# Meta block moved from last to first of the row blocks in a hybrid attention, convolution and state-space layer on Trainium2

## Chip, cores and metric

The kernel runs on the 8 cores of one Trainium2 chip, two dies of four cores. Each core computes 128 tokens of the output and works alone: there is no exchange between cores. The time is that of the slowest core, in device microseconds (us). TensorE (PE in the profile) multiplies, with its weight loads shown apart as PEld; VectorE is DVE, ScalarE is ACT, GpSimd is POOL, and SyncE (SP) issues all transfers from one queue, in order.

## What is computed

One layer on 1,040 rows: 16 learned meta tokens followed by 1,024 tokens, each of 1,024 channels.

```python
h = concat([meta, x])
u = rmsnorm(h, norm_w)                  # x * rsqrt(mean(x*x) + eps) * norm_w
proj = einsum('bld,de->ble', u, w_in)   # 7184 columns: q, k, v, gates, conv, z, xbc, dt
y = concat([diff_attention(q, k, v) * silu(g), short_conv(...) * silu(g), ssd(z, xbc, dt)])
h = h + einsum('ble,ed->bld', y, w_out)
return rmsnorm(h, final_norm_w)[:, N_META:]
```

Everything is float32. The kernel splits each factor into a rounded high part and the rest (hi and lo), and adds three products: hi by hi, hi by lo, lo by hi.

## The kernel before

Each core has the rows up to the end of its own 128 tokens, zeros in front, so that all cores run one program on 1,040 rows: a block 0 of 16 rows (columns 0 to 15, the meta block) and blocks 1 to 8 of 128 rows. A plan in Python (`plan`) writes one list of steps, and every engine walks it and runs its own share of each step; semaphores tie the engines together.

The opening does this for each row block, in the order of `X_ORDER`: `x_load` (SP, 512 KB, or 64 KB for block 0), `x_square` (ACT, sum of squares), `x_mean` (POOL, two small operations), `x_scale` (DVE, row scale times norm weight), `x_turn` (PE, eight transposes into PSUM), `x_high` (ACT, the rounded part into `u_hi`) and `x_low` (DVE, the rest into `u_lo`). Against every block, PE runs the first weight unit, V0 (256 columns): `project` is the eight hi-by-hi matmuls (L1399), then comes the `x_turn` of the next block, and `project_rest` is the eight hi-by-lo (L1404) and eight lo-by-hi (L1407) matmuls. The first block has its own form (L1389, L1392, L1395), so that it can begin on half of the weights. `split` makes hi (ACT, L720) and lo (DVE, L938) of one raw weight chunk; V0 consists of chunks 0 and 1.

Here `X_ORDER` is (1, 2, ..., 8, 0): the meta block comes last. Its product is short. u's hi and lo stand side by side as 48 columns of weights in `u_meta`, and 16 matmuls (L1377, L1378) give it. The index `a` of a step is the place in this order, not the block. A buffer of `x_buf` is shared by places 0 and 5 and 8, 1 and 6, 2 and 7, and a load waits for the turn of the place that had the buffer.

`norm_w` arrives as one row. PE spreads it over the partitions with a matmul against ones (L1283), DVE copies both halves out (`norm_rows`, L942), and all `x_scale` steps read it. `keep_busy` issues matmuls with no use for their result (L1277, each seen as two in the trace): `BUSY` = (3, 5, 4) of them ahead of the norm row, ahead of the first turn, and behind the first turn.

The steps ahead of the loop, in order, on all engines: `norm_rows`; for places 0 and 1 square, mean, scale, turn; high and low of place 0; splits 0 and 1; square and mean of place 2; high of 1; scale of 2; low of 1; the loads of places 5 and 6. After the loop comes unit V1 (272 columns, L1413 to L1415) against the same blocks, then all other units.

Of the kernel before, what the change touches and what calls it, by code (L numbers as in the profile page):

```python
# [20 lines left out]
ALU = mybir.AluOpType  # L21
# [5 lines left out]
D = 1024  # L27
# [42 lines left out]
BUSY = (3, 5, 4)  # L70
# [6 lines left out]
X_ORDER = (1, 2, 3, 4, 5, 6, 7, 8, 0)  # L77
# [323 lines left out]
def build(nc, seq, real, row_params, par_cols, w_chunks, w_wide, norm_w, w_out, attn_lambda, final_norm_w, out):  # L401
    w_out_rows = w_out.rearrange("a k n -> (a k) n")

    with ExitStack() as ctx:
# [105 lines left out]
        real_s = convs[:, 0:OWN0]  # L510

# [14 lines left out]
        x_in = [sem(f"x_in{n}") for n in range(XBUFS)]  # L526
        norm_in, norm_pe, norm_ok, x_n_first = (sem(n) for n in ("norm_in", "norm_pe", "norm_ok", "x_n_first"))
# [82 lines left out]
        def _(eng):  # L610
            for step, a in STEPS:
# [22 lines left out]
                elif step == "x_load":  # L634
                    n = rows_of(X_ORDER[a])
                    ca, cb = token_cols(X_ORDER[a])
                    if x_before(a) is not None:

                        eng.wait_ge(x_tr, x_before(a) + 1)
                    eng.dma_start(x_buf[X_HOME[a]][0:n, :], seq[ca:cb, :]).then_inc(x_in[X_HOME[a]], 16)  # L640
                elif step == "norm_load":
                    eng.dma_start(norm_row[0:1, :], norm_w).then_inc(norm_in, 16)
                elif step == "params_load":
                    eng.dma_start(par[:, :], par_cols).then_inc(params_in, 16)
                    eng.dma_start(row_par, row_params).then_inc(params_in, 16)
                    eng.dma_start(lam_in, attn_lambda).then_inc(params_in, 16)
                elif step == "real_load":
                    eng.dma_start(real_s, real[0, :].partition_broadcast(P)).then_inc(real_in, 16)
                elif step == "late_load":


                    eng.wait_ge(o_ok, 1)
                    eng.wait_ge(yc_lo_ok, 1)
                    eng.wait_ge(c_ok, 1)
                    eng.dma_start(h_res[:, :], seq[OWN0:L, :]).then_inc(h_in, 16)
                    eng.dma_start(w_fin, final_norm_w.partition_broadcast(P)).then_inc(fin_in, 16)
                elif step == "finish":
                    for n in range(2):
                        eng.wait_ge(f_ok[n], 1)
                        eng.dma_start(out[:, n * HALF:(n + 1) * HALF], w_fin[:, n * HALF:(n + 1) * HALF]).then_inc(out_st, 16)  # L660
                    eng.wait_ge(out_st, 32)
# [249 lines left out]
        def _(eng):  # L911
# [17 lines left out]
            for step, a in STEPS:  # L929
# [9 lines left out]
                elif step == "norm_rows":  # L939
                    for n in range(2):  # L940
                        eng.wait_ge(norm_pe, n + 1)
                        eng.tensor_copy(norm_row[:, n * HALF:(n + 1) * HALF], norm_ps[n]).then_inc(norm_ok, 1)  # L942
                elif step == "x_scale":
# [4 lines left out]
                    if a == 0:  # L948

                        eng.wait_ge(norm_ok, 2)  # L950
                        eng.scalar_tensor_tensor(x[:, 0:HALF], x[:, 0:HALF], rs[:, 0:1], norm_row[:, 0:HALF], ALU.mult, ALU.mult).then_inc(x_n_first, 1)
                        at = slice(HALF, D)
                    eng.scalar_tensor_tensor(x[:, at], x[:, at], rs[0:n, a:a + 1], norm_row[0:n, at], ALU.mult, ALU.mult).then_inc(x_n, 1)
# [76 lines left out]
                elif step == "evac":  # L1030
# [3 lines left out]
                    if kind == "V" and X_ORDER[part] == 0:  # L1034

                        r = META
# [10 lines left out]
                    elif kind == "V" and n == 1:  # L1047
                        b = X_ORDER[part]
                        r = rows_of(b)
                        if part == 0:  # L1050
                            eng.wait_ge(params_in, 48)
# [221 lines left out]
        def _(eng):  # L1273
# [15 lines left out]
            keep_busy(BUSY[1], ident)  # L1289
            for step, a in STEPS:  # L1290
# [8 lines left out]
                if step == "x_turn":  # L1299
                    n = rows_of(X_ORDER[a])  # L1300
                    if a == 0:
                        eng.wait_ge(x_n_first, 1)
                    else:
                        eng.wait_ge(x_n, a + 1)
                    for k in range(KD):
                        if a == 0 and k == HK:
                            eng.wait_ge(x_n, 1)
                        ins = turn(u_ps[a % 2][:, k * P:k * P + n], x_buf[X_HOME[a]][0:n, k * P:(k + 1) * P], n)
                    ins.then_inc(x_tr, 1)
                    if a == 0:  # L1310
                        keep_busy(BUSY[2], ident)
# [17 lines left out]
                elif step in ("project", "project_rest"):  # L1329
# [29 lines left out]
                    else:  # L1359
# [9 lines left out]
                        if kind == "V" and b == 0:  # L1369

                            if step == "project" and n == 0:
                                continue
                            eng.wait_ge(freed["s"], at // 2 + 1)
                            for k in range(KD):
                                if k % HK == 0:
                                    eng.wait_ge(unit_lo, 2 * u + k // HK + 1 if u > 0 else 2)
# [6 lines left out]
                        if (kind, n, part) == ("V", 0, 0):  # L1383

                            for half in range(2):
                                ks = range(half * HK, (half + 1) * HK)
                                eng.wait_ge(unit_hi, half + 1)
# [5 lines left out]
                            eng.wait_ge(unit_lo, 2)  # L1393
# [201 lines left out]
```

## Time and profile before

| | |
|---|---|
| median of 3 runs | 404.62 us (404.54 to 405.01) |
| profiled execution, time | 404.57 us |
| its span, slowest core | 402.8 us (cores 402.4 to 402.8) |
| PE busy | 392.5 us, 97% |
| DVE busy | 287.4 us, 71% |
| ACT busy | 200.4 us, 50% |
| mean transfer rate | 111 GB/s |

The difference of 1.8 us between the time and the span lies outside the first and last instruction. PE is busy in nearly every slice of the span. A busy PE is not a PE at its peak, since matmuls overlap; the chain that ended last gives the pace of one matmul.

### The profile page before, as it was taken

The page shows a single profiled execution, that of the slowest core. Times are in us where ns is not written, and L with a number is a line of the kernel's source. Part 1 is how long each engine was busy: PE and PEld are TensorE (multiplying, and loading weights), DVE is VectorE, ACT ScalarE, POOL GpSimd, SP SyncE. Part 2 cuts the span into 40 slices and gives each one's busy share as a digit, 9 for nine tenths or more (in the row PEclk, how much of TensorE's full clock was granted, in tenths as well). Part 3 has the DMA queues.
Part 4 walks back from the last instruction along what each step waited for, and adds up shares of the span by engine and source line. Part 5 has one row for each costly group of instructions (what it writes and reads, how often), then busy time and mean ns, then how long its engine had stood idle before and what let it go on. Part 6 is the DMA issues. An engine that isn't in the chain of part 4 may idle for free.

```text
span 402.8 us, 6756 instructions; the slowest of 8 cores (402.4 to 402.8 us)
## 1 busy us (share of the span) xinstructions
PE 392.5 (97%) x2652; PEld 376.1 (93%) x2652; DVE 287.4 (71%) x514; ACT 200.4 (50%) x361; POOL 14.2 (4%) x40
## 2 busy tenths in 40 slices
PE   8999999999999999999999999999999999999992
PEld 6999999998999999999999999999999999998771
DVE  2867523697768939687877965688656995789784
ACT  3766421673546346543555624373445644563662
POOL 3221000000000000000100000000000000000010
PEclk9999999999999999999999999999999999999997
DMA  7952470570333505361110510114110431528951
GB/s 201 310 183 60 121 188 2 153 213 28 129 106 104 159 2 158 124 188 55 49 57 2 156 55 0 54 40 131 39 54 1 142 120 54 161 85 254 312 128 53
DMA packets 12595, 44.63 MB, mean 111 GB/s; under 512 B 1666, under 2 KB 1667, under 8 KB 12564
## 3 DMA queue, kind: packets, MB, share of 16 engines
q1 hardware_dynamic: 12564, 44.21, 36.7%
q8 instruction: 21, 0.34, 0.3%
q14 instruction: 10, 0.08, 0.1%
HBM read 43.68 MB, written 0.52 MB: 110 GB/s over the span
## 4 chain that ended last, share of the span: by engine, by line
PE 90%; DVE 4%; issue 4%; ACT 1%; POOL 0%; POOLq 0%; ACTq 0%
PE ps L1341 15%; PE ps L1343 15%; PE ps L1342 15%; PE ps L1287 6%; PE ps L1413 4%; PE ps L1415 4%; PE ps L1414 4%; PE ps L1496 3%; PE ps L1355 3%; PE ps L1448 2%; PE ps L1404 2%; PE ps L1399 2%; PE ps L1407 2%; DVE n_lo L938 1%; PE ps L1277 1%
## 5 line engine op out<-in xcount | busy, mean ns | idle before, releaser
L1341 PE MATMUL ps<-u_hl,t_hi 128*128 128x346 f32 (+1 forms) x384 | 125.4, 327 | 0.7 <-DVE convs L1077 0.6
L1343 PE MATMUL ps<-u_hl,t_lo 128*128 128x346 f32 (+1 forms) x384 | 123.5, 321 | 0.0
L1342 PE MATMUL ps<-u_hl,t_hi 128*128 128x346 f32 (+1 forms) x384 | 123.2, 321 | 0.0
L1341 PEld LDWEIGHTS ps<-u_hl,t_hi 128*128 128x128 f32 x384 | 72.2, 188 | 1.6 <-DVE convs L1077 0.8
L1342 PEld LDWEIGHTS ps<-u_hl,t_hi 128*128 128x128 f32 x384 | 72.2, 188 | 0.3
L1343 PEld LDWEIGHTS ps<-u_hl,t_lo 128*128 128x128 f32 x384 | 72.2, 188 | 0.0
L1156 DVE SCALAR_TENSOR_TENSOR region<-region,par 128x346 f32<-128x346 f32 (+1 forms) x108 | 62.3, 577 | 8.9 <-ACT region L858 6.2
L938 DVE TENSOR_TENSOR n_lo<-raw_w,n_hi 128x1024 fp32r<-128x1024 f32 (+1 forms) x48 | 57.8, 1223 | 8.5 <-ACT n_hi L720 8.4
L808 ACT COPY region<-ps 128x346 f32<-128x346 f32 (+1 forms) x36 | 16.2, 450 | 70.8 <-PE ps L1343 70.8
L720 ACT CAST n_hi<-raw_w 128x1024 fp32r<-128x1024 f32 (+1 forms) x48 | 49.2, 1051 | 4.0 <-PE ps L1539 2.2
L1413 PE MATMUL ps<-n_hi,u_hl 128*128 128x256 f32 (+1 forms) x160 | 45.8, 286 | 0.4 <-DVE n_lo L938 0.4
L1415 PE MATMUL ps<-n_hi,u_hl 128*128 128x256 f32 (+1 forms) x160 | 45.7, 285 | 0.0
L1414 PE MATMUL ps<-n_lo,u_hl 128*128 128x256 f32 (+1 forms) x160 | 45.5, 284 | 0.0
L1413 PEld LDWEIGHTS ps<-n_hi,u_hl 128*128 128x128 f32 x160 | 30.3, 190 | 1.0 <-issue 0.8
L1414 PEld LDWEIGHTS ps<-n_lo,u_hl 128*128 128x128 f32 x160 | 30.1, 188 | 0.0
L1415 PEld LDWEIGHTS ps<-n_hi,u_hl 128*128 128x128 f32 x160 | 30.1, 188 | 0.0
L858 ACT ACTIVATE region<-region,par 128x346 f32<-128x346 f32 (+1 forms) x36 | 24.4, 678 | 10.1 <-PE ps L1287 7.3
L1287 PE MATMUL ps<-ident,region 128*128 128x128 f32 (+2 forms) x212 | 28.2, 278 | 0.0
L1287 PEld LDWEIGHTS ps<-ident,region 128*128 128x128 f32 (+2 forms) x212 | 24.0, 141 | 2.0 <-issue 1.0
L1355 PE MATMUL ps<-u_hl,n_hi 128*128 128x264 f32 x96 | 23.6, 330 | 0.0
L686 POOL TENSOR_TENSOR small<-small 128x1 f32<-128x1 f32 (+2 forms) x15 | 9.6, 640 | 357.1 <-DVE small L1241 189.8
L935 DVE TENSOR_TENSOR t_lo<-raw_w,t_hi 128x1024 fp32r<-128x1024 f32 x16 | 19.5, 1220 | 2.9 <-ACT t_hi L720 2.9
(236 smaller groups left out, 587.4 us busy)
## 6 DMA issues: line engine op xcount, KB each, us to landing
raw_w<-w_chunks SPq DMA_DIRECT2D x54, 512.0 KB, 4.4
region<-seq SPq DMA_DIRECT2D x8, 512.0 KB, 10.2
region<-in_w_out SPq DMA_DIRECT2D x8, 512.0 KB, 6.3
raw_w<-in_w_out SPq DMA_DIRECT2D x8, 512.0 KB, 5.6
raw_w<-w_wide SPq DMA_DIRECT2D x2, 544.0 KB, 14.2
gates<-seq SPq DMA_DIRECT2D x1, 512.0 KB, 10.2
convs<-in_final_norm_w SPq DMA_DIRECT2D x1, 512.0 KB, 11.0
out<-convs SPq DMA_DIRECT2D x2, 256.0 KB, 2.5
```

The source lines that it names most:

```text
L720: eng.copy(hi, raw).then_inc(tile_hi if which == "tile" else unit_hi, 1)
L858: eng.activation(dst, raws[i % 2][:, 3 + ca:3 + cb], ACT.Identity, bias=par[:, R_CB + col:R_CB + col + 1], scale=par[:, R_CW + 48 + col:R_ ...
L938: eng.tensor_tensor(lo, raw, hi.bitcast(F32), ALU.subtract).then_inc(unit_lo, 1)
L1156: ins = eng.scalar_tensor_tensor(dst, raws[i % 2][:, j + ca:j + cb], par[:, R_CW + 16 * j + col:R_CW + 16 * j + col + 1], dst, ALU.mult, A ...
L1287: return eng.transpose(dst, src, ident[0:n, 0:n])
L1341: eng.matmul(dst[:, 0:cb - ca], hi, u_hi[:, k, ca:cb], start=k == 0, stop=False)
L1342: eng.matmul(dst[:, 0:cb - ca], hi, u_lo[:, k, ca:cb], start=False, stop=False)
L1343: ins = eng.matmul(dst[:, 0:cb - ca], lo, u_hi[:, k, ca:cb], start=False, stop=k == KD - 1)
L1355: ins = eng.matmul(dst[:, 0:2 * OC].rearrange("p (s n) -> p s n", s=2), hi[:, k, :], u_hl[:, :, k, cols], start=k == 0, stop=k == KD - 1)
L1413: eng.matmul(dst[0:r, 0:w], u_hi[:, k, ca:cb], hi[:, k, :], start=k == 0, stop=False)
L1414: eng.matmul(dst[0:r, 0:w], u_hi[:, k, ca:cb], lo[:, k, :], start=False, stop=False)
L1415: ins = eng.matmul(dst[0:r, 0:w], u_lo[:, k, ca:cb], hi[:, k, :], start=False, stop=k == KD - 1)
```

## The change

The meta block becomes the first of the row blocks. Its norm weight no longer comes from the row that PE spreads, but from a second transfer of `norm_w`, repeated over 16 partitions. The load order becomes: norm row, block 0, norm rows for block 0, block 1, chunks 0 and 1, blocks 2 to 5, chunks 2 and 3, parameters. Both splits of V0 stand ahead of the high part of block 1. `BUSY` becomes (3, 3, 2), of which none stands ahead of the first turn: three stand behind the first turn and two behind the second. The special form for half weights goes to block 1 (without a wait for weights), and the meta block's V0 product gets a form that waits for hi and lo of each half of the weights.

```diff
-BUSY = (3, 5, 4)
+BUSY = (3, 3, 2)
...
-X_ORDER = (1, 2, 3, 4, 5, 6, 7, 8, 0)
+X_ORDER = (0, 1, 2, 3, 4, 5, 6, 7, 8)
...
-    for name, arg in (("norm_load", 0), ("x_load", 0), ("x_load", 1), ("load", 0), ("load", 1), ("x_load", 2), ("x_load", 3),
-                      ("x_load", 4), ("load", 2), ("load", 3), ("params_load", 0)):
+    for name, arg in (("norm_load", 0), ("x_load", 0), ("norm_load", 1), ("x_load", 1), ("load", 0), ("load", 1), ("x_load", 2),
+                      ("x_load", 3), ("x_load", 4), ("x_load", 5), ("load", 2), ("load", 3), ("params_load", 0)):
...
-    s.add("norm_rows", 0)
     for a in (0, 1):
+        s.add("norm_rows", a)
         s.add("x_square", a)
...
     s.add("split", 0)
     s.add("split", 1)
     s.split = 2
+    s.add("x_high", 1)
+    s.add("x_low", 1)
     s.add("x_square", 2)
     s.add("x_mean", 2)
-    s.add("x_high", 1)
     s.add("x_scale", 2)
-    s.add("x_low", 1)
-    s.add("x_load", 5)
     s.add("x_load", 6)
...
+        norm_meta = convs[0:META, 0:D]
...
-                    eng.dma_start(norm_row[0:1, :], norm_w).then_inc(norm_in, 16)
+                    if a == 0:
+                        eng.dma_start(norm_row[0:1, :], norm_w).then_inc(norm_in, 16)
+                    else:
+                        eng.dma_start(norm_meta, norm_w.partition_broadcast(META)).then_inc(norm_meta_in, 16)
...
-                    if a == 0:
+                    if X_ORDER[a] == 0:
+                        eng.wait_ge(norm_meta_in, 16)
+                    by = norm_meta if X_ORDER[a] == 0 else norm_row[0:n, :]
+                    if a == 1:
...
-            keep_busy(BUSY[1], ident)
...
-                    if a == 0:
-                        keep_busy(BUSY[2], ident)
+                    if a < 2:
+                        keep_busy(BUSY[1 + a], ident)
...
-                            if step == "project" and n == 0:
+                            eng.wait_ge(freed["s"], at // 2 + 1)
+                            if n == 0:
+                                for half in range(2):
+                                    ks = range(half * HK, (half + 1) * HK)
+                                    eng.wait_ge(unit_hi, half + 1)
+                                    for k in ks:
+                                        eng.matmul(dst[0:META_M, 0:w], u_meta[:, k, :], hi[:, k, :], start=k == 0, stop=False)
+                                    eng.wait_ge(unit_lo, half + 1)
+                                    for k in ks:
+                                        ins = eng.matmul(dst[0:META_M, 0:w], u_meta[:, k, :], lo[:, k, :], start=False, stop=k == KD - 1)
+                                ins.then_inc(done, 1)
                                 continue
...
-                        if (kind, n, part) == ("V", 0, 0):
+                        if (kind, n, part) == ("V", 0, 1) and step == "project":
...
-                                eng.wait_ge(unit_hi, half + 1)
...
-                            eng.wait_ge(unit_lo, 2)
+                            continue
+                        elif (kind, n, part) == ("V", 0, 1):
```

## Rows read from the trace of the kernel before

**Rows 1.** The page: busy time of PE, and the chain that ended last by engine

```profile
PE 392.5 (97%) x2652; PEld 376.1 (93%) x2652; DVE 287.4 (71%) x514; ACT 200.4 (50%) x361; POOL 14.2 (4%) x40
PE 90%; DVE 4%; issue 4%; ACT 1%; POOL 0%; POOLq 0%; ACTq 0%
```

**Rows 2.** All waits of PE, core 1: us in total, times, longest

```profile
PE ps L1277 <- POOL ones L668: 1.1, 1, 1.1
PE ps L1341 <- DVE convs L1077: 0.6, 1, 0.6
```

**Rows 3.** Chain of core 1 in its first 46 us: start, us, what

```profile
6.43 2.43 PE ps L1277 x10
8.87 1.79 PE ps L1287 x8
10.66 1.71 PE ps L1277 x8
...
16.54 0.93 PE ps L1399 x8
17.47 1.02 PE ps L1287 x8
...
39.88 0.59 PE ps L1287 x8
40.48 1.13 PE ps L1404 x8
41.61 0.95 PE ps L1407 x8
42.56 0.12 PE ps L1377
...
44.38 0.12 PE ps L1413
```

**Rows 4.** Chain of core 0 in its first 46 us

```profile
11.62 1.22 DVE u_hl L962
12.85 2.28 DVE n_lo L938 x2
15.17 1.21 PE ps L1395 x8
```

**Rows 5.** Timeline of core 1, issue and first block: start, us, engine, line, what

```profile
1.19 0.82 SPq L640 DMA_DIRECT2D region<-seq  x2
...
5.71 1.06 ACT L726 ACTIVATE z_tok<-region 128x1024 f32<-128x1024 f32 x1 [3.44 <-DMA region<-seq]
...
7.89 0.75 DVE L951 SCALAR_TENSOR_TENSOR region<-region,small,gates 128x512 f32<-128x512 f32 x1 [0.72 <-POOL small L686]
...
8.55 0.74 DVE L953 SCALAR_TENSOR_TENSOR region<-region,small,gates 128x512 f32<-128x512 f32 x1
...
11.60 2.00 ACT L720 CAST n_hi<-raw_w 128x1024 fp32r<-128x1024 f32 x2
```

**Rows 6.** Transfers of core 1 issued around 1.6, 2.1 and 2.5 us: us to landing

```profile
region<-seq SPq DMA_DIRECT2D x1, 512.0 KB, 6.9
...
raw_w<-w_chunks SPq DMA_DIRECT2D x1, 512.0 KB, 7.7
...
raw_w<-w_chunks SPq DMA_DIRECT2D x1, 512.0 KB, 8.8
```

**Rows 7.** Transfers of core 1 issued from 28 to 34 us

```profile
raw_w<-w_chunks SPq DMA_DIRECT2D x1, 512.0 KB, 4.6
region<-seq SPq DMA_DIRECT2D x1, 64.0 KB, 2.5
```

**Rows 8.** Timeline of core 1, the meta block's low part

```profile
41.64 0.17 DVE L959 MEMSET q_flat<- 128x128 f32 x1
41.73 0.23 DVE L960 TENSOR_TENSOR q_flat<-ps,q_flat 128x128 fp32r<-128x128 f32 x1
41.87 0.28 DVE L962 TENSOR_TENSOR u_hl<-ps,u_hl 128x128 fp32r<-128x128 f32 x1
```

**Rows 9.** PE timeline of core 3, which got its fast clock early

```profile
8.66 1.54 PE L1287 MATMUL ps<-ident,region 128*128 128x128 f32 x8
10.04 1.06 PE L1277 MATMUL ps<-ident 128*128 128x128 f32 x8
```

**Rows 10.** PE timeline of core 2, late fast clock

```profile
8.66 1.91 PE L1287 MATMUL ps<-ident,region 128*128 128x128 f32 x8
10.37 1.90 PE L1277 MATMUL ps<-ident 128*128 128x128 f32 x8
12.08 1.07 PE L1287 MATMUL ps<-ident,region 128*128 128x128 f32 x8
```

More of the change, by code:

```diff
@@ L526, in build @@
         x_in = [sem(f"x_in{n}") for n in range(XBUFS)]
+        norm_meta_in = sem("norm_meta_in")
         norm_in, norm_pe, norm_ok, x_n_first = (sem(n) for n in ("norm_in", "norm_pe", "norm_ok", "x_n_first"))
@@ L647, in _ @@
                 elif step == "real_load":
+                    eng.wait_ge(x_n, 1)
                     eng.dma_start(real_s, real[0, :].partition_broadcast(P)).then_inc(real_in, 16)
@@ L939, in _ @@
                 elif step == "norm_rows":
-                    for n in range(2):
-                        eng.wait_ge(norm_pe, n + 1)
-                        eng.tensor_copy(norm_row[:, n * HALF:(n + 1) * HALF], norm_ps[n]).then_inc(norm_ok, 1)
+                    eng.wait_ge(norm_pe, a + 1)
+                    eng.tensor_copy(norm_row[:, a * HALF:(a + 1) * HALF], norm_ps[a]).then_inc(norm_ok, 1)
                 elif step == "x_scale":
@@ L1034, in _ @@
                     if kind == "V" and X_ORDER[part] == 0:
+                        if n == 1:
+                            eng.wait_ge(params_in, 48)
                         r = META
@@ L1049, in _ @@
                         r = rows_of(b)
-                        if part == 0:
-                            eng.wait_ge(params_in, 48)
                         eng.wait_ge(v_ok, part + 1)
@@ L1300, in _ @@
                     n = rows_of(X_ORDER[a])
-                    if a == 0:
+                    if a == 1:
                         eng.wait_ge(x_n_first, 1)
@@ L1305, in _ @@
                     for k in range(KD):
-                        if a == 0 and k == HK:
-                            eng.wait_ge(x_n, 1)
+                        if a == 1 and k == HK:
+                            eng.wait_ge(x_n, 2)
                         ins = turn(u_ps[a % 2][:, k * P:k * P + n], x_buf[X_HOME[a]][0:n, k * P:(k + 1) * P], n)
                     ins.then_inc(x_tr, 1)
-                    if a == 0:
-                        keep_busy(BUSY[2], ident)
+                    if a < 2:
+                        keep_busy(BUSY[1 + a], ident)
                 elif step == "lam_out":
@@ L1369, in _ @@
                         if kind == "V" and b == 0:
-                            if step == "project" and n == 0:
+                            eng.wait_ge(freed["s"], at // 2 + 1)
[9 more added lines that the diff above has]
+                                ins.then_inc(done, 1)
                                 continue
-                            eng.wait_ge(freed["s"], at // 2 + 1)
                             for k in range(KD):
                                 if k % HK == 0:
-                                    eng.wait_ge(unit_lo, 2 * u + k // HK + 1 if u > 0 else 2)
+                                    eng.wait_ge(unit_lo, 2 * u + k // HK + 1)
                                 eng.matmul(dst[0:META_M, 0:w], u_meta[:, k, :], hi[:, k, :], start=k == 0, stop=False)
```

4 lines of the change are left out of this document (2 added, 2 removed).

## The prediction

> **What bounds the kernel now.** I read the page first: PE is busy 97% of the span and is 90% of the chain that ended last [rows 1]. Then all waits of PE: the longest in 402.8 us is 1.1 us at the very start, the next 0.6 us [rows 2]. So a change that only reorders can gain in one place alone, the first 16 us, where PE is busy with work that has no use. There I read the chain of the first 46 us. On core 1, the slowest, PE runs ten and then eight matmuls of keep_busy from 6.43 to 12.37 us around the first turn, and reaches the first regular block (L1399) at 16.54; from there nothing but matmuls follows, up to unit V1 (L1413) at 44.38 [rows 3]. On core 0 the chain leaves PE: low part of the first block from 11.62, both low parts of the weights from 12.85, and PE's third product at 15.17 [rows 4]. DVE is what the opening waits for, and DVE's chain hangs on the landing of the first block: landing 5.7, scale at 7.89 and 8.55 until 9.29 [rows 5]. After 16.5 us only PE counts.
>
> So the sum has two terms: when the first regular block can start, and how much PE work stands between that and V1. What follows V1 is the same work in nearly the same slots, and a shift of V1 should reach the end whole.
>
> **Work behind the start.** From L1399 of the second block (16.54) to V1 (44.38) PE needs 27.84 us: seven full blocks, six full turns, and the meta block's turn 0.59, its product 44.38 - 42.56 = 1.82, and 0.19 by which the L1404 group beside it (1.13) is longer than a group of eight else (0.93, 0.95) [rows 3]. The meta block is then gone from this stretch: 27.84 - 2.60 = 25.24 us, counted from L1399 of block 2 in the new order.
>
> **When it can start.** Step by step, core 1.
> - SP: two short transfers go ahead of block 1. Two block loads took 0.82 us to issue [rows 5], so 0.41 each: block 1 is issued at 1.19 + 0.82 = 2.01, chunks 0 and 1 at about 2.4 and 2.9. Issue to landing was 4.5 us for the first large transfer (1.19 to 5.7) [rows 5], 6.9 for the second, 7.7 and 8.8 for the next [rows 6]. Taken by place in the queue: block 1 lands at 6.5 (before 5.7), chunk 0 at 9.3, chunk 1 at 10.6, block 2 near 12.2. The price of the two short transfers is this 0.8 us.
> - Meta block: 64 KB took 2.5 us [rows 7], so it is here at 3.7. Landing to scale takes 7.89 - 5.71 = 2.2 us [rows 5]; scale from 5.9 to 7.2 (1.27 for 16 rows, as for 128), turn from 7.2. The 16 rows of norm weight are of the same size and issued 0.4 later, so by 4.1 to 4.5: hidden. If they took as long as a large one (4.5), 6.1, it would still be no more than 0.2.
> - DVE: the second copy of the norm row lies between both scales (7.2 to 7.9) and is hidden, as is the first. Scale of block 1: 6.5 + 2.2 = 8.7, until 10.1 (1.4 as 7.89 to 9.29). Then low of the meta block 0.5 [rows 8], both weight lows 2.3 [rows 4], low of block 1 1.3: until 14.3. ACT runs beside it: casts of the chunks (2.0 for two [rows 5]) at 9.3 and 10.6 to 11.6, high of block 1 to 12.65, square of block 2 to 13.7.
> - PE: eight short turns from 7.2 to about 8.2; six matmuls at the slow pace of 1.71 / 8 = 0.214 [rows 3] make 1.3, to 9.5; turn of block 1 1.7, to 11.3; four more, to 12.15; then the 16 meta matmuls, at 0.117 (1.82 / 16 is 0.114 [rows 3]) as the weight parts come, the last four behind 13.0: to 13.6. Block 1: four, then the wait for its low part at 14.3, then 12 at 0.118: 15.7.
> - Block 2: square ends at 13.7, the row scale is there at 14.8, DVE's scale ends at 16.1, turn to 17.05, rest of block 1 (8 matmuls, 0.95) to 18.0, and L1399 of block 2 at 18.1. Block 2's landing (12.2) is half a us ahead of ACT's square (12.65), so the transfer isn't the bound here.
>
> V1 starts at 18.1 + 25.24 = 43.35 against 44.38: **a gain of 1.0 us** where nothing else happens. It is less than the 2.6 us of meta work taken from the dense stretch: the rest is paid back because one more full block (block 1 to 2) stands behind a DVE chain that begins 0.8 us later.
>
> **The clock.** The matmuls of keep_busy show two levels: eight take 1.06 on core 3 from 10.04 [rows 9], while the same eight take 1.90 on core 2 from 10.37 [rows 10]. These are the 2.4 and the 1.2 GHz level. Core 3 rose in its first turn (8 in 1.54 [rows 9] where core 2 has 1.91 [rows 10]), core 2 near 12.1 and core 1 in its second turn, which begins at 12.37 and takes 1.08 where the first took 1.79 [rows 3]. What both did before it was full-size matmuls without a gap since 6.43 [rows 3]. So the rise came 3.2 to 6.2 us after 6.43; the one-row matmuls of the norm and the ones before brought none. In the new order the ten matmuls ahead of the turn are gone, PE has a gap from 6.4 to 7.2, then eight turns of 16 rows, and dense full-size work from 8.2 only: rise at 11.4 to 14.4 by the same lag (an estimate). Before 12.15 this costs nothing, since DVE is late. On a core that rises at 14.4, the meta matmuls run at 0.214: (14.4 - 12.15) / 0.214 = 10.5 done, 5.5 left, end 15.05, block 1 to 16.9, turn 17.8, rest 18.8: V1 at 44.0, a gain of 0.35. The slowest core counts, and it was a late riser before, too. Between 1.0 and 0.35 I take 0.7, nearer the middle since late rise and late landing need not meet: 404.57 - 0.7 = **403.9 us**. The profiled execution (404.57) and the median (404.62) agree within 0.05.
>
> The Trainium skill (TensorE: Matmul & The Clock Gate, section Part 4: PE-mode transpose) says that transposes don't count as activity for the clock gate the way matmuls do, and its section Why this matters for your kernels asks for TensorE to be kept busy without a break. By that rule the two turns of the new opening would not help, and the rise would come behind block 1's product. The trace of core 3 speaks against the first half of it: the pace rose while turns were running.
>
> **Other edits.** The load of place 8 is now a full block of 512 KB that waits for the turn of place 5, as before the 64 KB. That turn ends near 27.3; 4.6 us [rows 7] gives 31.9, and its square is due at 33.2. If it takes 6.9 as in a full queue [rows 6], it is 1 us late, and the turn of block 8 has about 1 us of room: nothing to 0.2 us. Load of place 5 waits for the meta turn (8.2) and holds back only V1's weights and the parameters, which nothing reads before V1 is near. The wait of `real_load` for the first scale is long over. In V1 the meta block comes first: its product needs V1's last low part only after 8 matmuls, and the splits are one full block further ahead. No price.
>
> **Rivals.**
> - *Late landing of the small transfers.* The first transfers may be as slow as a large one: meta at 5.7 instead of 3.7. Scale then ends at 9.2, the copy of the norm row at 9.9, block 1's scale at 11.3: 1.2 late, gain 1.0 - 1.2 = -0.2, 404.8. Against it: 64 KB in 2.5 [rows 7].
> - *The clock rises behind block 1* (slower). If turns of 16 rows and 48-column weights don't count as work, or the gap does, PE is at 0.214 for the meta product (12.15 to 15.6), for block 1's first 16 (19.0) and the turn (20.7 instead of 17.05): 3.65 lost, or 2.5 where the rise falls in between. It decides from a rise later than about 16 us. 404.57 - 1.0 + 2.5 to 3.65: 406.1 to 407.2. For it: the one-row matmuls counted for nothing. Against it: the meta matmuls use all 128 rows, and four us of full-size work precede them (8.2 to 12.15).
> - *The change doesn't do what it says:* DVE's chain stays the bound and all is given back, 404.5. For this to be so block 2's scale would have to come a us later than I have it, by a landing of block 2 at 13.2 instead of 12.2.
>
> **How the numbers follow.** Forecast (403.2 to 404.3, with the spread of the two clock cases and 0.4 us of landings between cores): 0.62. Small transfers late 0.08, given back 0.12, late clock 0.18. A difference under 0.2% (0.8 us) is about what a measurement here can't tell from none; the forecast lies just inside it, so its 0.62 is split: faster 0.40 and same 0.22. Same also holds the next two, 0.20. Slower has 0.18. The range leaves out a tenth at the top, inside the late-clock case: 403.2 to 406.2.
>
> **What would show it.** The meta scale begins near 5.9 and block 1's at 8.7; DVE's low of block 1 ends at 14.3; L1399 of block 2 starts at 18.1 (warm) to 18.8; V1's first matmul at 43.3 to 44.0. A PE pace of 0.214 in L1389-like groups of block 1 is the slower rival; a scale of the meta block after 7 is the first rival. If block 8's square waits for its transfer, my reading of the loads is wrong.

## The result, and the profile after

| | before | after |
|---|---|---|
| median | 404.71 us (13 runs beside those of after) | 405.78 us (13 runs) |
| ratio | | 1.0018 (95%: 1.0009 to 1.0026) |
| profiled execution, time | 404.57 us | 405.79 us |
| its span, slowest core | 402.8 us | 404.0 us |
| spans of its cores | 402.4 to 402.8 us | 401.1 to 404.0 us |

One of the 13 executions of after was in a slower state (451.38 us, four cores at a granted clock of 0.82 to 0.83), and the ratio leaves it out. 1.0018 of 404.7 is 0.7 us slower, where 0.7 us faster was forecast. The direction was wrong; the time lies inside the range.

The first view is the span and granted clock of each core.

```profile
core 0: 401.7 us, clock 0.997
core 1: 404.0 us, clock 0.998
...
core 5: 403.3 us, clock 0.997
core 6: 401.1 us, clock 0.996
...
```

Before, all eight ended within 0.4 us. Now (left out: 402.9, 401.6, 401.2 for cores 2 to 4, 402.8 for core 7) one core of each pair (0/1, 2/3, 4/5, 6/7) is 0.8 to 1.3 us shorter than before and the other 0.1 to 1.2 us longer, with the same mean clock. The time is that of the slowest core, so the gain of four cores doesn't show. The page itself tells none of this: busy times and the chain by engine answer to [rows 1] with little moved.

```profile
PE 392.1 (97%) x2644; PEld 375.5 (93%) x2644; DVE 287.6 (71%) x514; ACT 200.5 (50%) x361; POOL 13.8 (3%) x40
PE 87%; DVE 4%; issue 4%; ACT 2%; DMA 2%; POOL 1%; SPq 0%; POOLq 0%; ACTq 0%
```

One entry is new: 2% DMA. The chain of core 6, the shortest, from its start (start, us, what), answers to [rows 3, 4]. L1294 is the turn, L1284 keep_busy, L1383 and L1386 the meta product, L1403 and L1406 block 1's first form, L1414 (L1399 of before) block 2's first product.

```profile
1.19 1.97 DMA region<-seq
...
6.79 1.01 PE ps L1294 x8
7.79 1.58 PE ps L1284 x6
9.37 1.71 PE ps L1294 x8
11.08 0.85 PE ps L1284 x4
11.93 0.56 PE ps L1383 x4
12.50 0.47 PE ps L1386 x4
...
15.86 1.08 PE ps L1294 x8
...
18.12 1.19 PE ps L1414 x8
```

This is the forecast nearly line by line: meta landing 3.16 (forecast 3.7), turn 6.79 (7.2), block 1's turn at 9.37 (9.6), meta product from 11.93 (12.15) at the fast pace, block 2's product at 18.12 (18.1). Now the same chain of core 1, the longest:

```profile
2.01 6.12 DMA region<-seq
8.16 1.16 ACT z_tok L731 x2
...
10.26 0.76 DVE region L958
...
11.06 1.97 PE ps L1294 x8
13.03 0.85 PE ps L1284 x4
13.89 0.85 PE ps L1383 x4
...
16.45 0.62 PE ps L1386 x4
17.07 0.47 PE ps L1403 x4
...
18.95 0.89 PE ps L1294 x8
...
21.02 1.18 PE ps L1414 x8
```

Two things differ. The chain starts at block 1's transfer, which takes 6.12 us instead of 4.5 [rows 5], so that the scale begins at 10.26 and the turn at 11.06. And the meta product runs at the slow pace (0.213 each) until 16.66, 3.18 us for 16 matmuls. Between keep_busy and the turn PE now has a gap, as its timeline shows (the idle time before a group stands in brackets, with its releaser):

```profile
7.95 1.65 PE L1284 MATMUL ps<-ident 128*128 128x128 f32 x6
11.06 1.97 PE L1294 MATMUL ps<-ident,region 128*128 128x128 f32 x8 [1.46 <-DVE region L958]
```

PE's first matmul of V1 (L1392) by the PE timelines of core 1 and of core 6:

```profile
46.18 0.29 PE L1392 MATMUL ps<-n_hi,q_flat 128*48 128x272 f32 x1
```

```profile
43.29 0.29 PE L1392 MATMUL ps<-n_hi,q_flat 128*48 128x272 f32 x1
```

By the same view it was at 44.22 and 43.74 before. The other cores follow their landings ("rise" is the first matmul at the fast pace, to within one matmul):

| core of after | block 1, issue to landing | rise | V1 | V1 before |
|---|---|---|---|---|
| 0 | 4.1 | 13.9 | 43.9 | 44.1 |
| 1 | 6.1 | 16.7 | 46.2 | 44.2 |
| 2 | 5.8 | 14.7 | 45.1 | 44.1 |
| 3 | 4.2 | 13.3 | 43.7 | 43.8 |
| 4 | 4.0 | 11.5 | 43.4 | 44.0 |
| 5 | 6.1 | 15.2 | 45.5 | 43.9 |
| 6 | 3.7 | 12.0 | 43.3 | 43.7 |
| 7 | 5.5 | 14.5 | 44.9 | 44.0 |

In the kernel before, with nothing but a 4 KB row ahead, block 1 took 4.2 to 4.5 us on cores 1, 3, 4 and 6 and 3.2 to 3.6 us on the other core of each pair. So every pair had a slower core already, by 0.7 to 1.2 us, and core 1, whose 4.5 us the prediction read, was one of them. After, the slower core is 1.5 to 2.1 us behind. The 64 KB transfers ahead of it took 2.0 to 2.5 us each: the small ones were on time, the large one behind them was late. How far a pair's transfers lag shows in windows of 2.00 to 6.00 us, for cores 0 and 1 (busy time of each engine with its instruction count, then granted clock, share of the DMA engines, GB/s). Before:

```profile
2.00:6.00 4.00, 4.00 (x8) 1.59 (x7) 0.69 (x1) 1.41 (x4) 1.31 (x6) 1.00 1.06 272
2.00:6.00 4.00, 4.00 (x8) 1.59 (x7) 0.69 (x1) 0.55 (x3) 1.30 (x6) 1.00 0.94 216
```

After:

```profile
2.00:6.00 4.00, 4.00 (x8) 1.59 (x7) 1.16 (x2) 1.42 (x4) 2.03 (x8) 1.00 0.90 224
2.00:6.00 4.00, 4.00 (x8) 1.59 (x7) 1.09 (x2) 1.42 (x4) 2.03 (x8) 1.00 0.71 136
```

Half-us windows of core 1 show where its transfer stands still (a packet counts, with its bytes and its whole time, in the window in which it starts). Before, 3.5 to 4.5 us:

```profile
3.50:4.00 0.50, 0.50 (x2) 0.33 (x1) 0.00 (x0) 0.00 (x0) 0.04 (x1) 1.00 0.91 270
4.00:4.50 0.50, 0.50 (x1) 0.01 (x1) 0.00 (x0) 0.00 (x0) 0.00 (x0) 1.00 1.30 295
```

After:

```profile
3.50:4.00 0.50, 0.50 (x2) 0.33 (x1) 0.00 (x0) 0.50 (x1) 0.04 (x1) 1.00 1.38 90
4.00:4.50 0.50, 0.50 (x1) 0.01 (x1) 0.00 (x0) 0.50 (x2) 0.00 (x0) 1.00 0.00 0
```

The share of the DMA engines is high in 3.5 to 4.0 us and the rate is not: packets are open for long and move little, and in the next half us none starts. The work behind the start is as forecast: from block 2's product (21.02) to V1 in the chain (46.34) core 1 takes 25.32 us, against 25.24.

Behind V1 there is a difference that was not forecast. From V1's first matmul to the last matmul all eight cores take 351.08 to 351.13 us, before 351.21 to 351.27; from there to the start of DVE's last operation 2.84 to 2.86 us, before 3.21 to 3.23. Most of that is one gap on DVE near the end of the kernel. Core 1 before, and after:

```profile
397.85 0.16 DVE L1266 SCALAR_TENSOR_TENSOR small<-small 128x1 f32<-128x1 f32 x1 [0.44 <-DVE small L1264]
```

```profile
399.34 0.16 DVE L1273 SCALAR_TENSOR_TENSOR small<-small 128x1 f32<-128x1 f32 x1
```

The source of this step is the same in both kernels. The gap is 0.42 to 0.45 us on all cores of before and of the five kernels below that are built on it, and under 0.1 us in after and the ten built on that; why is not known. So after gets 0.5 us by what lies behind the opening, and V1 shows better than the time what the opening does.

### The profile page after: what moved, and what is told of

It reads as the page before. It is cut to its first block, busy times and chain, and to the rows that moved or that the text cites. A ratio compares the mean times of both kernels' runs of the same rounds, so it can differ in the third digit from the quotient of the medians.

```text
span 404.0 us, 6743 instructions; the slowest of 8 cores (401.1 to 404.0 us)
## 1 busy us (share of the span) xinstructions
PE 392.1 (97%) x2644; PEld 375.5 (93%) x2644; DVE 287.6 (71%) x514; ACT 200.5 (50%) x361; POOL 13.8 (3%) x40
## 3 DMA queue, kind: packets, MB, share of 16 engines
HBM read 43.74 MB, written 0.52 MB: 110 GB/s over the span
## 4 chain that ended last, share of the span: by engine, by line
PE 87%; DVE 4%; issue 4%; ACT 2%; DMA 2%; POOL 1%; SPq 0%; POOLq 0%; ACTq 0%
PE ps L1347 15%; PE ps L1349 15%; PE ps L1348 15%; PE ps L1294 6%; PE ps L1428 5%; PE ps L1430 4%; PE ps L1429 4%; PE ps L1511 3%; PE ps L1361 3%; PE ps L1463 2%; PE ps L1414 2%; PE ps L1419 2%; PE ps L1422 2%; DMA region<-seq 2%; DVE n_lo L943 1%
## 5 line engine op out<-in xcount | busy, mean ns | idle before, releaser
L1430 PE MATMUL ps<-n_hi,u_hl 128*128 128x256 f32 (+1 forms) x160 | 45.5, 284 | 0.0
L1294 PE MATMUL ps<-ident,region 128*128 128x128 f32 (+2 forms) x212 | 28.3, 279 | 2.0 <-DVE region L958 1.5
L1294 PEld LDWEIGHTS ps<-ident,region 128*128 128x128 f32 (+2 forms) x212 | 24.1, 143 | 5.5 <-issue 3.1
```

The costliest lines, as they stand in the source:

```text
L1294: return eng.transpose(dst, src, ident[0:n, 0:n])
L1430: ins = eng.matmul(dst[0:r, 0:w], u_lo[:, k, ca:cb], hi[:, k, :], start=False, stop=k == KD - 1)
```

## Experiments

All ratios are against the kernel before, measured beside each kernel on the same chip. Landings, rise and V1 are those of one profiled execution of each kernel. "Late" cores are those whose block 1 lands late; V1 is the start of that unit's first matmul. Names that begin with b are built on the kernel before, the others on the kernel after. One comparison holds for most of them: mean V1 was 43.97 on all cores before, and after it is 43.58 on the four early and 45.42 on the four late cores.

**Is it the transfers ahead, or the order?** `b1_short_ahead` is the kernel before with two short transfers that nothing reads.

```diff
-    for name, arg in (("norm_load", 0), ("x_load", 0), ...
+    for name, arg in (("norm_load", 0), ("short_load", 0), ("short_load", 1), ("x_load", 0), ...
...
+                elif step == "short_load":
+                    eng.dma_start(convs[32 * a:32 * a + 16, 0:D], seq[0:16, :]).then_inc(short_in, 16)
```

> The kernel before the change, with two transfers of 64 KB that nobody reads (into the free convs tile) ahead of block 1, and no other part of the change. Theory (place in the queue, and the other core of a pair taking its turn first): block 1 takes 5 to 6 us on one core of each pair and 3.5 to 4.5 on the other, lands at up to 8, and the time rises by 1 to 2 us to 405.6 to 406.6. Rival (the short transfers cost only their issue, 0.8 us): block 1 takes 3.2 to 4.5 on all cores, and the time rises by 0.5 to 0.8.

Measured 406.75 us, ratio 1.0047 (1.0035 to 1.0059). The even cores end at 402.5 to 403.0 us, the odd ones at 404.7 to 404.8; the first view's lines for three of them:

```profile
core 0: 403.0 us, clock 0.997
core 1: 404.8 us, clock 0.995
...
core 3: 404.7 us, clock 0.995
...
```

Block 1 took 3.6 to 4.0 us on the even cores and 5.9 on the odd ones. Core 1, first matmul of V1:

```profile
46.43 0.28 PE L1417 MATMUL ps<-n_hi,u_hl 128*128 128x272 f32 x1
```

The transfers alone widen the split of each pair, from 0.7 to 1.2 us before to 1.9 to 2.3 us, and cost 1.9 us. V1 is at 44.48 on the early cores and 46.37 on the late ones (means). The kernel after has the same transfers and V1 at 43.58 and 45.42, so its order is worth 0.9 us on both kinds. Up to V1 the change is two effects: transfers +0.5 (early) and +2.4 us (late), order -0.9. On the kernel's time the 0.5 us behind V1 come on top, which b1 does not have.

**Is it that block 1 is issued late?** `b4_late_issue` holds the issue back by some 1.5 us and puts nothing ahead.

```diff
+                    if a == 0:
+                        eng.wait_ge(consts, 3)
                     eng.dma_start(x_buf[X_HOME[a]][0:n, :], seq[ca:cb, :]).then_inc(x_in[X_HOME[a]], 16)
```

> The kernel before the change with block 1's issue held until a constant of POOL is there (about 2.7 us instead of 1.2), and nothing put ahead of it. Theory P (the lateness alone): one core of each pair takes 5 to 6 us from issue to landing, so lands at 8 to 8.7, V1 at 46.5 to 47. Theory B (what stands ahead counts): 3.2 to 4.5 us on all cores, landing at 5.9 to 7.2, V1 at 44.5 to 45.6, time 405.5 to 406.3.

Measured 406.47 us, 1.0041 (1.0026 to 1.0057). Block 1 took 3.3 to 5.0 us, near the 3.2 to 4.5 of before and short of 6. The time is lost all the same, since it landed at 6.0 to 7.7 us: V1 44.7 to 46.2. So a late landing costs, whatever its cause (the wait holds the loads behind block 1 back too, and they are part of this price); and the long transfer comes from what runs ahead, not from a later issue.

**How much ahead, and in what shape?** `b2_tiny_ahead` makes the two unread transfers 4 KB, one row each; `b5_short_wide` makes them 64 KB over all 128 partitions.

```diff
-                    eng.dma_start(convs[32 * a:32 * a + 16, 0:D], seq[0:16, :])...
+                    eng.dma_start(convs[32 * a:32 * a + 1, 0:D], seq[0:1, :])...
```

> The kernel before the change with two transfers of one row (4 KB each) that nobody reads ahead of block 1, in place of two of 64 KB. Theory P (block 1 suffers from its place and time in the queue: it is issued 0.8 us later and meets the other core's traffic): the late core of each pair still takes 5 to 6 us, time as with the 64 KB transfers, 406.3 to 406.9. Theory B (the short transfers' bytes, laid on 16 partitions, hold the transfer engines): block 1 takes 3.2 to 4.5 us on all cores as in the kernel before, lands 0.8 later, and the time is 405.0 to 405.6.

Measured 405.78 us, 1.0032 (1.0018 to 1.0046). Block 1 took 3.5 to 4.9 us: two transfers ahead without their bytes do not bring the 5.9 us of b1. One core nonetheless reached V1 at 46.7. Its chain goes through the second weight chunk, which landed at 14.1 us:

```profile
3.10 11.00 DMA raw_w<-w_chunks
```

The same transfer took 7.9 to 9.8 us in the kernel before. So for block 1 it is the volume that counts and not the number; for the time this run decides nothing.

```diff
-                    eng.dma_start(convs[32 * a:32 * a + 16, 0:D], seq[0:16, :])...
+            def par_src(a):
+                return seq[OWN0:L, 128 * a:128 * a + 128]
...
+                    eng.dma_start(convs[:, 128 * a:128 * a + 128], par_src(a))...
```

> The kernel before the change with two transfers of 64 KB ahead of block 1 that nobody reads, this time spread over all 128 partitions (512 bytes each) instead of 16 rows of 4 KB. Theory W (it is the volume ahead of block 1 that lets one core of a pair stall): one core of each pair takes 5.5 to 6 us for block 1 again, V1 at 46 and more there, time 406.2 to 406.9. Theory N (it is the shape, 16 partitions and one packet for each engine, that does it): block 1 takes 3.3 to 4.8 us on all cores, as behind two transfers of one row, time 405.6 to 406.3 by the later issue alone.

Measured 1.0046 (1.0028 to 1.0064). On this chip cores 6 and 7 had a granted clock of 0.98 in all kernels, before too, so cores 0 to 3 are compared for the kernels that ran here: 404.1 to 404.5 us, where the slowest of the four was at 402.9 before (mean of its executions). Block 1 took 5.6/5.0 and 5.3/4.5 us in their pairs. The volume counts in this shape too, spread more evenly over a pair. Added up over a pair, block 1 takes 7.7 to 8.4 us with nothing but the norm row ahead (before, b3, b4) and 9.2 to 10.5 with two short transfers (after, b1, b5).

**Does another order of the loads help?** `a1_block1_first` issues block 1 first, with both short ones behind it; `a2_norm_behind` puts only the norm rows behind it.

```diff
-    ("norm_load", 0), ("x_load", 0), ("norm_load", 1), ("x_load", 1), ("load", 0), ...
+    ("norm_load", 0), ("x_load", 1), ("x_load", 0), ("norm_load", 1), ("load", 0), ...
```

> The changed kernel, with block 1's transfer issued first (at 1.2 us, as before the change) and the two 64 KB transfers of the meta block behind it. Theory (the loss is block 1's late landing, 7.5 to 8.1 us on four cores, by its place in the queue): block 1 lands at 4.5 to 5.7 on all cores, its first scale starts at or before 9.0 instead of up to 10.3, V1 starts at 43.3 to 44.3 on all cores, and the time is 403.5 to 404.3. Rival (what counts is the clock alone, which rises late because PE has a gap and small work): the first product of the meta block still runs at the slow pace, V1 starts near 45 on some cores, time 405.2 to 405.8. Risk named: the meta block may land 1 to 2 us later behind 512 KB, and its square stands ahead of block 1's on ACT.

Measured 1.0053 (1.0039 to 1.0066), 406.6 to 407.6 us: the slowest of those that ran beside it (a2, b1, d1). Block 1 took 3.7 to 5.2 us, and the meta block 3.8 to 5.5 us behind it, where it had taken 2.0 to 2.4; its square stands ahead of block 1's on ACT, and so block 1's scale came at 9.6 to 11.2 us. The delay only changed place.

```diff
-    ("norm_load", 0), ("x_load", 0), ("norm_load", 1), ("x_load", 1), ("load", 0), ...
+    ("norm_load", 0), ("x_load", 0), ("x_load", 1), ("norm_load", 1), ("load", 0), ...
```

> The changed kernel with only the repeated norm row moved behind block 1, so that one short transfer stays ahead of it and block 1 is issued at 1.6 instead of 2.0 us. Theory (place in the queue): about half of what putting block 1 first gains, time 404.5 to 405.0, and on the four late cores block 1 takes 5.0 to 5.5 us instead of 5.5 to 6.1. Rival (the transfer that reads one row 16 times is slow by itself and holds the queue): block 1 takes 3.2 to 4.5 on all cores, as before the change, and the gain is as large as with block 1 first.

Measured 405.6 us, 1.0014 (1.0003 to 1.0025). Block 1 took 3.4 to 6.0 us, the norm rows 3.6 to 5.8, and the meta scale, which waits for them, came at 5.7 to 8.0. Near the kernel after.

**The same transfers from another queue.** `c1_act_queue` issues both short ones from ACT at its start (0.79 and 1.21 us), and block 1 from SP at 1.19 us, as before. So one of them is ahead of block 1 and one beside it.

```diff
-    ("norm_load", 0), ("x_load", 0), ("norm_load", 1), ("x_load", 1), ("load", 0), ...
+    ("norm_load", 0), ("x_load", 1), ("load", 0), ...
...
+            eng.dma_start(x_buf[0][0:META, :], seq[0:META, :]).then_inc(x_in[0], 16)
+            eng.dma_start(norm_meta, norm_w.partition_broadcast(META)).then_inc(norm_meta_in, 16)
```

> The changed kernel with the two short transfers of the meta block issued from ACT's own queue at its start, so that SP issues block 1 at 1.2 us as before the change. Theory P (place in SP's queue): block 1 takes 3.2 to 4.5 us on all cores and lands at 4.4 to 5.7; the meta block is there by 4.5; V1 starts at 42.6 to 43.8; time 403.2 to 404.0, faster than both. Theory B (the bytes on 16 partitions hold the transfer engines whichever queue they come from): one core of each pair takes 5 to 6 us again, lands at 7, and the time stays between 404.2 and 405.2.

Measured 405.2 us, 1.0005 (0.9996 to 1.0014). Block 1 still took 5.6 to 6.6 us on one core of each pair and 4.1 to 4.5 on the other; V1 42.9 to 43.4 and 45.3 to 45.7. What was saved is SP's time to issue, 0.8 us, not the slow transfer. The norm rows took 5.8 to 6.8 us on the late cores, so that there the meta scale came at 7.1 to 8.1; that is part of their late V1. The Trainium skill (DMA: Bandwidth & Descriptors, section Issuing engines are not separate DMA queues) says that transfers started by another engine run on the same DMA engines, and that only sequencer time is saved. These numbers agree.

**Fewer bytes.** `c2_norm_from_pe` drops the transfer of norm rows and scales the meta block by PE's norm row; `c3_act_meta_only` also issues the meta block from ACT.

```diff
-                        eng.wait_ge(norm_meta_in, 16)
-                    by = norm_meta if X_ORDER[a] == 0 else norm_row[0:n, :]
+                        eng.wait_ge(norm_ok, 2)
+                    by = norm_row[0:n, :]
```

> The changed kernel without the repeated norm row: the meta block is scaled by the row that PE spreads, both copies of it standing ahead of the first scale. One short transfer is left ahead of block 1, which is issued at 1.6 us. The meta scale starts at 7.2 instead of 5.6 and ends at 8.5. Theory W or N: with half the short volume, block 1 takes 3.5 to 5 us, lands at 5.1 to 6.6, V1 at 43.2 to 44.6, time 404.0 to 404.8. Rival (one short transfer is enough for the stall): 5.5 to 6 us on one core of each pair, time 405.3 to 405.9.

> As the kernel without the repeated norm row, and the meta block's transfer is issued by ACT, so that SP issues block 1 at 1.2 us. Theory: block 1 lands at 4.4 to 6, its scale starts when the meta scale has ended (8.5), V1 at 42.9 to 44.0, time 403.6 to 404.4, faster than both. Rival (64 KB beside block 1 are enough for the stall whichever queue they take): one core of each pair lands it at 6.5 to 7.5, V1 up to 45.3, time 404.8 to 405.4.

Measured 0.9997 (0.9986 to 1.0008) and 1.0002 (0.9992 to 1.0013); cores 0 to 3 at 402.9 to 403.3 and 403.2 to 403.5 us. In c2 block 1 took 3.5 to 5.9 us, and its pairs add up to 9.3 to 10.0. With the 8.0 to 10.0 of a2, which has one short transfer ahead too, that lies between none and two. In c3 block 1 took 3.9 to 5.3 us, and V1 came at 44.9 to 45.7. The price in both is a meta scale at 7.3 on every core, since PE's norm row is ready no earlier, and in c2 V1 at 44.9 to 45.3 everywhere: the early cores lose what the late ones win.

**Is it the clock?** `d1_busy_ahead` gives the kernel after three keep_busy ahead of the first turn; `d2_busy_filled` fills the gap behind it as well. `b3_no_busy` is the opposite edit on the kernel before.

```diff
+            keep_busy(3, ident)
             for step, a in STEPS:
```

> The changed kernel with three keep-busy matmuls put back ahead of the first turn (from 6.4 to 7.9 us), which closes the first gap of PE. Theory of both causes: the gap on the four late cores lies later (9.5 to 11.1 us, while block 1 is awaited), so it stays, and the time stays within 0.5 us of 405.8. Rival (the clock alone, lost in the first gap): the fast pace comes 1.5 us earlier on all cores and the time falls by about 1 us, to 404.8.

Measured 405.4 us, 1.0016 (1.0004 to 1.0028). Rise 11.8 to 15.6, V1 44.0 to 45.9. No change.

```diff
-BUSY = (3, 3, 2)
+BUSY = (3, 6, 4)
...
+            keep_busy(3, ident)
```

> The changed kernel with PE kept busy through both gaps: three matmuls ahead of the first turn and six and four behind the turns, in place of none, three and two. Theory (half of the loss on the late cores is the slow clock in the meta product, 16 matmuls at 0.213 instead of 0.117 us, and in what follows): the fast pace is there by 12.7 us on all cores, the latest V1 is at 44.7 instead of 46.2, and the time is 404.2 to 404.9. Rival (the clock is only late because DVE is late, and nothing is lost by it): V1 on the late cores stays within 0.4 of 46, time 405.4 to 406; the early cores lose up to 0.7 by the longer filling.

Measured 405.78 us, 1.0023 (1.0014 to 1.0032). The rise came at 12.5 to 14.4 on all cores, and V1 at 45.1 to 45.9 on all. Core 1, whose block 1 took as long as in after (6.0 and 6.1 us):

```profile
8.98 2.86 PE ps L1284 x12
11.84 1.71 PE ps L1294 x8
13.54 1.10 PE ps L1284 x8
14.64 0.46 PE ps L1384 x4
```

The gap is gone and the meta product runs fast, 1.8 us instead of 3.2, but the filling itself holds the turn back by 0.8 us (11.84 against 11.06). V1 moved from 46.18 to 45.57: of the 1.4 us that the fast product wins, 0.8 are paid for the filling. On the early cores the filling brought only loss: V1 at 45.1 to 45.9 there, on average 1.9 us later than in after.

```diff
-BUSY = (3, 5, 4)
+BUSY = (3, 0, 4)
```

> The kernel before the change without the keep-busy matmuls ahead of the first turn (five matmuls, 6.4 to 8.9 us), so that PE has a gap of 1.5 us and dense full-size work only from 7.9 on. It measures the clock by itself, as no transfer and no other step moves. Theory (the fast pace comes 3.2 to 6.2 us behind the start of dense full-size work): it comes at 11 to 14.2, the first product (16 matmuls from 13.4) and the third run partly at the slow pace on late cores, V1 up to 0.8 later, time 405.0 to 405.6. Rival (the clock depends on something else, such as the time since the start): no change of pace, time within 0.2 of before.

Measured 1.0003 (0.9989 to 1.0018), cores 0 to 3 at 402.2 to 402.7 us as before. The rise came at 11.8 to 13.8 instead of 9.7 to 12.7. In the order before, PE waits for DVE there, and a late rise costs nothing.

How much is landing and how much clock? Two cores with nearly equal rise (13.3, 13.6) and landings at 6.2 and 8.0 us (core 3 of after, core 5 of d1) have V1 at 43.7 and 44.8: landing 1.0 us. Two with nearly equal landing (8.0 and 8.1) and rises at 13.6 and 16.7 (core 5 of d1, core 1 of after) have 44.8 and 46.2: clock 1.4 us. These are single cores of different kernels, so the split is an estimate.

**Is the meta product the load on the path?** `e1_no_meta_product` leaves out 15 of the 16 matmuls of the meta block's V0 product.

```diff
-                                for half in range(2):
...
+                                eng.wait_ge(unit_hi, 1)
+                                ins = eng.matmul(dst[0:META_M, 0:w], u_meta[:, 0, :], hi[:, 0, :], start=True, stop=True)
...
```

> The changed kernel with 15 of the 16 matmuls of the meta block's V0 product left out (its v values are not computed). Theory (on cores where block 1 lands late, the meta product at the slow pace, 16 at 0.213 us, stands ahead of block 1's and is what PE finishes last; with it gone DVE's low part of block 1 is the bound): on cores with block 1 at 8 us V1 starts near 44.7 instead of 45.5 to 46.2, on the early ones at 43.0 to 43.4, and the time falls by 1.0 to 1.5 us against the changed kernel, to about 404.4. Rival (landing alone, the product hidden beside DVE's work): V1 on the late cores stays above 45.3 and the time within 0.4 of 405.7.

Measured 406.05 us, 1.0031 (1.002 to 1.0043): no faster with 15 matmuls less. The theory missed. The rival has the time, and V1 on three of the four late cores (45.8 to 46.5, and 45.0 on core 7), but not by its reason: the product was not hidden, since block 1's first matmul came at 13.97 us on core 0, and at 16.91 on core 1 of after with a landing 0.2 us later. The chain of core 0, a late one here:

```profile
14.26 1.21 DVE u_hl L973 x2
...
15.51 1.23 PE ps L1401 x4
16.73 0.85 PE ps L1398 x4
17.59 0.85 PE ps L1401 x4
18.44 1.70 PE ps L1294 x8
...
21.33 1.18 PE ps L1410 x8
```

Without the product PE waits for DVE's low part, and the clock rises at 19.2 to 20.1 us on three of the late cores, where it had risen within the meta product, at 14.5 to 16.7, on all four of after: block 1's product and the turn of block 2 run at the slow pace, which costs at least what the product had cost. On the fourth the rise came at 16.0. Slow, the meta product was work on the path; taken away, it moved the rise back on three cores of four.

**Less filling.** `e2_norm_pe_no_busy` is c2 with `BUSY` = (3, 0, 2); `e3_act_fewer_busy` is c1 with one keep_busy behind each turn.

```diff
-BUSY = (3, 3, 2)
+BUSY = (3, 0, 2)
```

> The changed kernel with the meta block scaled by PE's norm row (one short transfer ahead of block 1) and no keep-busy matmuls behind the first turn, which held block 1's turn back to 11.3 us on all cores when the meta scale starts at 7.3. Block 1's turn then starts at 9.8, or when its scale is there. Theory: V1 at 43.8 to 44.8, about a us earlier than with them, and the time equal to the kernel before within 0.3 us, since one core of each pair still lands block 1 late. Rival (fewer full-size matmuls delay the fast pace by more than they free): rise behind 16, V1 at 45 to 46.

Measured 404.88 us, 1.0002 (0.9993 to 1.0011); V1 44.1 to 46.0. As c2.

```diff
-BUSY = (3, 3, 2)
+BUSY = (3, 1, 1)
```

> The kernel that issues both short transfers from ACT, with one keep-busy matmul behind each of the two turns instead of three and two. Theory: block 1's turn starts as soon as its scale is there, 0.5 to 1 us earlier on the cores where it lands early; on the late ones (block 1 at 7 to 7.8) nothing moves but the meta product starts 0.4 earlier: V1 42.5 to 45.3, time 404.6 to 405.2, no different from before. Rival (the keep-busy matmuls carry the clock): the fast pace comes later on the late cores, V1 up to 46, time above 405.6.

Measured 404.41 us, 0.9994 (0.9982 to 1.0005). The rise came at 11.4 to 13.8, no later than in c1 (10.7 to 15.5), V1 at 42.7 to 43.2 on early and 43.9 to 44.8 on late cores. The late cores end at 402.6 (core 3) and the shortest, an early one, at 400.6:

```profile
...
core 3: 402.6 us, clock 0.995
...
core 5: 400.6 us, clock 0.997
```

It has the lowest ratio of all, 1.4 us under the kernel after by medians and 1.0 us by the ratios, but its interval doesn't part it from the kernel before. Its late cores still wait for block 1, as the chain of core 3 shows:

```profile
1.18 6.77 DMA region<-seq
```

## Why the prediction was wrong

- **Work behind the start: right.** 25.24 us forecast, 25.32 on core 1.
- **SP and the short transfers: right.** Block 1 was issued at 2.01. The short transfers took 2.0 to 2.5 us, the meta scale came at 5.4 to 5.8 (forecast 5.9), and the norm rows were hidden. The rival *Late landing of the small transfers* fell.
- **"The price of the two short transfers is this 0.8 us": this step failed.** The term "issue to landing was 4.5 us" was read from a queue with 4 KB ahead [rows 5] and carried to one with 132 KB ahead. It measured 3.7 to 4.2 us on four cores and 5.5 to 6.1 on the others: landing 7.5 to 8.1, not 6.5. `b1_short_ahead` shows that the transfers do this alone, `b4_late_issue` that a later issue doesn't, `c1_act_queue` that another queue doesn't help. Core 1 alone was followed, by its own row, and [rows 6] were used for the transfers behind; that what is ahead of a first transfer might lengthen it had no bound above. On the early cores the transfer was shorter than the term, and V1 came at 43.3 to 43.9 where 43.35 to 44.0 stood. The gain was smaller all the same: 0.0 to 0.6 us, on average 0.3, against V1 of the same cores before, where 1.0 to 0.35 stood, since most cores before were ahead of core 1.
- **The clock: right in kind, too small in size.** A rise at "11.4 to 14.4" was estimated from dense full-size work from 8.2 us on. With block 1 late the work isn't dense: PE stands still for 1.5 us at 9.6 us and the rise comes at 14.5 to 16.7 on the late cores. There the meta product took up to 3.18 us instead of 1.9. (The prediction held the rise of core 3 within a turn against the rule on transposes that it cites. Ten full-size matmuls stood ahead of that turn, from 6.37 us, so the trace doesn't settle it.) That late rise and late landing "need not meet" was the argument for taking the middle; they met on all four late cores (rise 14.5 to 16.7, on the early ones 11.5 to 13.9), and those decide. `e1_no_meta_product` adds that this can't be priced by itself, since work taken away delays the rise.
- **The rival "the clock rises behind block 1" was right in its direction** and not in its size. It asked for a rise later than about 16 us, which core 1 alone had (16.66, within the meta product), and for 406.1 us or more. Of its grounds the gap was there, 1.5 us ahead of block 1's turn, but at a place that comes from the late landing. It was given 0.18.
- **"A shift of V1 should reach the end whole": partly.** Core 1 lost 1.96 us at V1 (44.22 to 46.18), and the span 1.2. ACT's last instruction starts at 400.16 instead of 398.67, 1.5 later; so 0.5 us went in between, most of it in DVE's gap near the end. All eight cores gained these 0.5 us. From DVE's last operation to the end, with the output transfer, it was 3.9 us instead of 4.0 to 4.3; it is 3.9 in the two kernels whose pairs end apart (after, b1), and 4.0 to 4.3 in two whose cores end close together (before, d2). The prediction put what follows V1 at nothing; it was 0.7 to 0.9 us on every core, and without it the kernel after would have been slower still.
- **Other edits** at nothing: no wait of PE between 22 and 380 us has a new cause.
- The chance for slower, 0.18, came from one mechanism. That two mild delays add up on the cores that decide was in none.

What stays open: why one core of a pair is held up. Which one it is has a mark in the traces. The time of the first instruction, counted from where a core's own trace begins, is 11 to 13 us on one core of each pair and 35 us to 24 ms on the other. In 67 of the 68 pairs of all 17 profiled executions the core with the 11 to 13 us is the one whose block 1 took longer: the odd one in all pairs of b1, and 1, 2, 5, 7 in after. The one exception is cores 4 and 5 of b2, which differ by 0.02 us. It may be that the order in which the two cores start decides; no run shows that. In the windows shown with the result the pair moves less in total (3.5 to 4.0 us: 303 on core 0 and 90 GB/s on core 1, before 361 and 270; 2.0 to 6.0 us: 224 and 136, before 272 and 216), so a common ceiling on the rate is not what the profile shows. A start of the short transfers on one core of each pair only wasn't tried.

## What to carry to other kernels

A transfer's latency at the start of a kernel holds for what was ahead of it, on this core and the one beside it: when small transfers are put ahead of the one that everything waits for, take a bound above from the transfers that had company. With eight cores and the slowest deciding, follow the core that the change treats worst, core by core, and don't average over delays that come together. Work moved into the first microseconds costs the slow clock's price on the cores where it has a gap ahead of it, and taking it away can delay the end of the slow clock. To judge a change of the opening, compare a point right behind it (here V1) as well as the time: 0.5 us of this kernel's time changed near its end.

## What the hardware showed that was not expected

- Two 64 KB transfers ahead of a 512 KB load, on all cores, bring that load from 4.2 to 4.5 us to 5.5 to 6.1 us on one core of each pair and leave the other at 3.7 to 4.2, from 3.2 to 3.6. Two of 4 KB do not (3.5 to 4.9 us on all).
- Leaving out 15 matmuls from the opening made no gain (406.05 us), since the fast clock came some 3 to 5 us later on three of the late cores.
- Fewer keep_busy matmuls behind the turns (two instead of five) brought no later rise: 11.4 to 13.8 us in e3, 10.7 to 15.5 in c1. The three more ahead of the first turn in d1 brought no earlier one.
- DVE waited 0.42 to 0.45 us between two small operations near the end in six kernels and under 0.1 us in eleven, with the same source there. The cause is not known.
